# A convolution block on eight cores: the last squares precede the output roundings, the last gate chunk follows the LayerNorm sums, and most output low parts move to VectorE

## The chip, the cores and the metric

The kernel runs on all 8 cores of one Trainium2 chip. Each core takes 256 of the 2048 tokens and reads the weights for itself; the cores don't talk to each other. The metric is the device time of the slowest core, in microseconds (us).

## What is computed

Depth is 1, so only the Conformer convolution mixer (mixer 0) runs, with D = 1024 and an inner width of E = 2048:

```
hn = rmsnorm(x, norm_g)
u = hn @ w_in                          # 1024 x 6144
a, b, gate = split(u, 3)
v = a * sigmoid(b)
v = causal_dwconv(v, w_dw) + b_dw      # 31 taps, per channel
v = layernorm(v, ln_g, ln_b)           # over the 2048 channels
x = x + (silu(v) * silu(gate)) @ w_out # 2048 x 1024
out = rmsnorm(x, final_g)
```

## The kernel before

Channels lie on the partitions, tokens on the free axis. TensorE multiplies the 48 blocks of 128 columns of `w_in` ("chunks", in the order ORDER: sigmoid part B, part A, now and then a gate G; the last ten chunks, 38 to 47, are gates) and then the 16 row blocks of `w_out` (chunks 48 to 63, blocks k = 0 to 15). A chunk's weights come by DMA into one of six slots of `w_raw`. Most chunks are "split": ScalarE rounds the weight to a high part `w_hi` (`make_hi`, line 364), VectorE or POOL takes the low part `w_lo` as the rest (`make_lo`, lines 493 and 691), and three products (high by high, high by low, low by high) replace one full fp32 product. Both parts live in seven slots, which TensorE frees. The chunks marked FULL, the first one and the last ten gates, are multiplied as fp32 straight from `w_raw` (line 732). All output chunks are split; their activations `y` are split too (`split_y`).

Five engines run written-out queues, and semaphores order them. Within a queue nothing overtakes.

- SyncE issues the weight loads in order (`load_w`, line 332). Load i waits until the user of chunk i - 6 is done with the slot: the matmul for a FULL chunk, the low part for a split one.
- ScalarE drains chunks out of PSUM (`drain`, line 380 for gates), makes high parts three chunks ahead (LOOK), makes 14 of the 31 taps as products for POOL, and squares the convolution's results by pairs of blocks (`square`, line 414). The first six gates are stored raw and take their silu in one instruction at the end (line 447).
- VectorE does 17 taps (line 543), merges POOL's sum (line 514), and makes most low parts. After the convolution it computes the variance (595), its diagonal (599) and epsilon (603), and then nine groups of `y` (Y_GROUPS: blocks 0, 1, then pairs): take the mean off (606), scale (611), gate (618), `split_y` (623). ScalarE does the swish between scale and gate (461) and the high part of y (469).
- POOL sums ScalarE's products, makes low parts of the output blocks listed in POOL_LO, and does the reciprocal square roots by a power (697, 702).
- TensorE multiplies the chunks (`project`), adds up mean and square over the channels with a matrix of constants (`add_sums`, lines 757 and 761, pairs 0 to 7), spreads the reciprocal root over the partitions (777), and runs the output (790): 12 blocks over all four accumulators, then the last four blocks accumulator by accumulator, and for each accumulator residual, norm and store.

In the kernel before, ScalarE's queue from the last input chunk on is: drain of chunk 47, square of pair 6, `make_hi` of output blocks 3 to 6 (chunks 51 to 54; EARLY is 55), silu of the raw gates, square of pair 7, square of the mean (450), diagonal (455), then the groups of y, with one further high part after each group from the third on. VectorE makes a low part at the same places (blocks 7 to 15), and POOL makes blocks 0 to 2, then the power, then blocks 3 to 6. TensorE's queue is: chunk 47, sums of pairs 6 and 7, spread, output.

Of the kernel before, what the change touches and what calls it, by code (L numbers as in the profile page):

```python
# [16 lines left out]
P = 128  # L17
# [29 lines left out]
RAW, SPLIT, PROD, PACC, SQ, UBANKS = 6, 7, 4, 6, 4, 4  # L47
POOL_LO = tuple(range(SPLIT))
POOL_LO_FIRST = 3
SHIFT_PAIRS = 2  # L50
# [31 lines left out]
SPLIT_CHUNKS = [i for i in range(N_ALL) if not FULL[i]]  # L82
EARLY = SPLIT_CHUNKS[nth_split(N_IN) + SPLIT - 1] + 1


# [75 lines left out]
SQUARE_STEP = [max(step_of(centered_at(p)) + 1, step_of(centered_at(0)) + 1 + p) for p in range(PAIRS)]  # L161
SUM_STEP = [step + 1 for step in SQUARE_STEP]
assert SHIFT_STEP + 2 <= step_of(CONV_AT[TAP, CENTER_PAIRS, 0, 0]) < N_IN


def conv_block_kernel(nc, xT, x_rows, ident_in, vec_in, w_dw, final_g, w_in, w_out, out):
# [4 lines left out]
    with ctx:  # L171
# [186 lines left out]
        def _(act):  # L358
# [68 lines left out]
            for i in range(N_IN):  # L427
# [7 lines left out]
                for p in range(PAIRS):  # L435
                    if SQUARE_STEP[p] == i:
                        square(p)
            drain(N_IN - 1)
            products(ACT_UNTIL[N_IN - 1], 2 * ACT_TAPS * PAIRS)
            for p in range(PAIRS - 1):  # L440
                if SQUARE_STEP[p] >= N_IN:
                    square(p)
            for i in range(N_IN + LOOK, EARLY):
                make_hi(i)

            act.wait_ge(gate_ready, RAW_GATES)
            nc.scalar.activation(gate[:, 0:RAW_GATES * TOK], gate[:, 0:RAW_GATES * TOK], ACT.Silu).then_inc(raw_silu, 1)
            square(PAIRS - 1)
            act.wait_ge(square_used, PAIRS)
            nc.scalar.activation(msq[:, :], bc_ps[:, 0:TOK], ACT.Square).then_inc(mean_sq, 1)  # L450

            act.wait_ge(var_col, TILES)
            act.wait_ge(v_rstd, 1)
            for t in range(TILES):
                nc.scalar.activation(diag[:, t * P:(t + 1) * P], ident[:, :], ACT.Copy, scale=v_r[:, t:t + 1])\
                  .then_inc(v_diag, 1)

            def swish(g):
# [13 lines left out]
            for g in range(len(Y_GROUPS)):  # L472
                if g + 1 < len(Y_GROUPS):
                    swish(g + 1)
                split_y(g)
                if g >= 2 and EARLY + g - 2 < N_ALL:
                    make_hi(EARLY + g - 2)
            for i in range(EARLY + len(Y_GROUPS) - 2, N_ALL):
                make_hi(i)
            for t in range(TILES):  # L480
# [6 lines left out]
        def _(dve):  # L487
# [143 lines left out]
            for g in range(len(Y_GROUPS)):  # L631
                apply_gate(g)
                if g + 2 < len(Y_GROUPS):
                    if g + 4 < len(Y_GROUPS):
                        take_mean_off(g + 4)
                    scale(g + 2)
                split_y(g)
                if g >= 2 and EARLY + g - 2 < N_ALL:
                    make_lo(EARLY + g - 2)
            for i in range(EARLY + len(Y_GROUPS) - 2, N_ALL):  # L640
                make_lo(i)

# [20 lines left out]
        def _(pool):  # L663
# [29 lines left out]

            for k in POOL_LO[:POOL_LO_FIRST]:
                make_lo(N_IN + k)
            pool.wait_ge(v_eps_set, 1)
            nc.gpsimd.tensor_tensor(v_r, v_eps, half4[:, 0:TILES], ALU.pow).then_inc(v_rstd, 1)
            for k in POOL_LO[POOL_LO_FIRST:]:
                make_lo(N_IN + k)
            for t in range(TILES):  # L700
# [4 lines left out]
        def _(pe):  # L705
# [12 lines left out]
            last.then_inc(x_bc, 1)  # L718

            def project(i):  # L720

# [4 lines left out]
                if FULL[i]:  # L726
                    wait_loaded(pe, i)
                    for k in range(KD):
                        if i == 0 and k % KX == 0:
                            pe.wait_ge(h_set, k // KX + 1)  # L730
                        at = (i % RAW) * D + k * P
                        last = nc.tensor.matmul(to, w_raw[:, at:at + P], hk(h, k, lo), start=k == 0, stop=k == KD - 1)  # L732
                else:
                    wait_lo(pe, i)
                    for k in range(KD):
                        if i == SPLIT_CHUNKS[0] and k % KX == 0:
                            pe.wait_ge(h_lo_set, k // KX + 1)
                        for n, (w, hp) in enumerate(((w_hi, h_hi), (w_hi, h_lo), (w_lo, h_hi))):
                            last = nc.tensor.matmul(to, stationary(w, i, k), hk(hp, k, lo),  # L739
                                                    start=k == 0 and n == 0, stop=k == KD - 1 and n == 2)  # L740
# [23 lines left out]

            for i in range(N_IN):
                project(i)
                if i == SHIFT_STEP:
                    sum_for_shift()
                for p in range(PAIRS):
                    if SUM_STEP[p] == i:  # L770
                        add_sums(p)
            for p in range(PAIRS):
                if SUM_STEP[p] >= N_IN:
                    add_sums(p)
            pe.wait_ge(v_diag, TILES)
            for t in range(TILES):
                last = nc.tensor.matmul(col_ps[:, t * P:(t + 1) * P], ones[:, :], diag[:, t * P:(t + 1) * P],
                                        start=True, stop=True)
            last.then_inc(v_bc, 1)

# [75 lines left out]
```

## Time and profile before

| | us |
|---|---|
| median of 2 runs (294.83 to 295.68) | 295.25 |
| the profiled execution | 295.59 |
| its span on the slowest core (2) | 293.7 |
| TensorE busy | 240.3 (82%) |
| VectorE busy | 226.5 (77%) |
| ScalarE busy | 187.9 (64%) |
| POOL busy | 182.9 (62%) |

The span runs from the first to the last instruction of a core. Busy time is an average over stages with different limits. In the tables L790 is line 790 of the kernel, PE is TensorE, PEld its weight load, DVE VectorE, ACT ScalarE, SP SyncE. An arrow in brackets names what ended the idle time of the engine before the instruction. Rows of consecutive matmuls overlap, so the distance between their starts is what one costs.

### The profile page before, as it was taken

Reading aid. Unit: us, or ns where it says so; the run is one execution under the profiler, and the core shown is the slowest. Engines: PE = TensorE matmul, PEld = TensorE weight load, DVE = VectorE, ACT = ScalarE, POOL = GpSimd, SP = SyncE. Lnnn points to the kernel's source line nnn. Section 1 sums busy time; section 2 is a strip of 40 time slices with the busy share of each in tenths; the row PEclk is TensorE's granted clock in tenths of the full one; section 3 lists DMA queues with packets and bytes.
Section 4 is the critical chain, followed back from the end, with each engine's and each line's share of the span. In section 5 each row is a group of like instructions: output and inputs, shape, how many; then the busy total and the mean of one; then the engine's idle time right before and its main releaser. Section 6 shows DMA issues by size and latency. Waiting matters only on the chain.

```text
span 293.7 us, 4010 instructions; the slowest of 8 cores (288.3 to 293.7 us)
## 1 busy us (share of the span) xinstructions
PE 240.3 (82%) x1344; PEld 217.3 (74%) x1344; DVE 226.5 (77%) x426; ACT 187.9 (64%) x366; POOL 182.9 (62%) x135
## 2 busy tenths in 40 slices
PE   0179999999893799966999999799942199999991
PEld 0158999999783699956999987688821178888880
DVE  0487589898997989896999999999802899973033
ACT  2438389796968977969887969863154457751020
POOL 1500029999999999999999999999300930000000
PEclk9999999999999599995999999988875568888886
DMA  7954984443364442443344025244272388200012
GB/s 153 282 201 117 253 276 146 144 139 90 132 154 134 142 135 85 143 145 101 116 142 143 3 73 147 68 145 142 73 198 88 99 253 289 78 0 1 0 65 80
DMA packets 11254, 37.98 MB, mean 129 GB/s; under 512 B 1376, under 2 KB 1632, under 8 KB 11232
## 3 DMA queue, kind: packets, MB, share of 16 engines
q1 hardware_dynamic: 11232, 37.71, 42.8%
q8 instruction: 11, 0.18, 0.3%
q14 instruction: 11, 0.09, 0.1%
HBM read 36.66 MB, written 1.05 MB: 128 GB/s over the span
## 4 chain that ended last, share of the span: by engine, by line
PE 40%; issue 26%; POOL 13%; ACT 9%; DMA 5%; DVE 4%; SPq 1%; DVEq 0%; POOLq 0%; ACTq 0%
PE u L790 16%; PE u L732 11%; POOL pacc L681 9%; PE u L739 9%; POOL pacc L686 3%; ACT prod L408 3%; PE bc_ps L761 3%; DMA x_sb<-xT_dram 3%; DMA w_raw<-w_out_dram 3%; ACT w_hi L364 1%; PE bc_ps L757 1%; ACT pacc L408 1%; ACT sq L414 1%; ACT pacc L405 1%; DVE conv L618 1%
## 5 line engine op out<-in xcount | busy, mean ns | idle before, releaser
L681 POOL TENSOR_TENSOR pacc<-pacc,prod 128x512 f32<-128x512 f32 x96 | 143.8, 1533 | 27.1 <-ACT prod L408 27.1
L543 DVE SCALAR_TENSOR_TENSOR acc<-v,wdw,acc 128x256 f32<-128x256 f32 x256 | 103.9, 481 | 0.0
L408 ACT ACTIVATE prod<-v,wdw 128x256 f32<-128x256 f32 x192 | 83.9, 500 | 20.6 <-POOL pacc L681 20.3
L739 PE MATMUL u<-h_hi,w_hi 128*128 128x286 f32 (+1 forms) x296 | 89.5, 303 | 1.8 <-DVE w_lo L493 1.7
L739 PE MATMUL u<-h_lo,w_hi 128*128 128x286 f32 (+1 forms) x296 | 87.6, 296 | 0.0
L739 PE MATMUL u<-h_hi,w_lo 128*128 128x286 f32 (+1 forms) x296 | 87.4, 295 | 0.0
L493 DVE TENSOR_TENSOR w_lo<-w_raw,w_hi 128x1024 fp32r<-128x1024 f32 x46 | 66.6, 1452 | 17.5 <-ACT w_hi L364 17.5
L364 ACT ACTIVATE w_hi<-w_raw 128x1024 fp32r<-128x1024 f32 x53 | 55.1, 1048 | 7.9 <-DMA w_raw<-w_out_dram 3.9
L739 PEld LDWEIGHTS u<-h_hi,w_hi 128*128 128x128 f32 x296 | 57.0, 193 | 2.9 <-issue 2.6
L739 PEld LDWEIGHTS u<-h_lo,w_hi 128*128 128x128 f32 x296 | 56.9, 192 | 0.3
L739 PEld LDWEIGHTS u<-h_hi,w_lo 128*128 128x128 f32 x296 | 56.8, 192 | 0.0
L732 PE MATMUL u<-h,w_raw 128*128 128x256 f32 (+1 forms) x176 | 45.5, 425 | 0.9 <-DVE h L576 0.9
L732 PEld LDWEIGHTS u<-h,w_raw 128*128 128x128 f32 x176 | 37.5, 214 | 8.0 <-issue 1.1
L790 PE MATMUL u<-w_hi,y_hi 128*128 128x512 f32 x64 | 28.4, 444 | 5.5 <-DVE y_lo L623 5.5
L702 POOL TENSOR_TENSOR stat<-stat 128x1 f32<-128x1 f32 x2 | 1.1, 548 | 51.0 <-DVE stat L652 51.0
L790 PE MATMUL u<-w_lo,y_hi 128*128 128x512 f32 x64 | 28.1, 439 | 0.0
L790 PE MATMUL u<-w_hi,y_lo 128*128 128x512 f32 x64 | 28.1, 439 | 0.0
L761 PE MATMUL bc_ps<-sq,ones_e 128*128 128x256 f32 x32 | 10.9, 474 | 13.3 <-ACT sq L414 13.3
L790 PEld LDWEIGHTS u<-w_hi,y_hi 128*128 128x128 f32 x64 | 14.3, 223 | 8.6 <-issue 5.7
L691 POOL TENSOR_TENSOR w_lo<-w_raw,w_hi 128x1024 fp32r<-128x1024 f32 x7 | 16.7, 2407 | 4.6 <-ACT w_hi L364 4.6
L761 PEld LDWEIGHTS bc_ps<-sq,ones_e 128*128 128x128 f32 x32 | 7.0, 231 | 16.0 <-ACT sq L414 15.0
L790 PEld LDWEIGHTS u<-w_hi,y_lo 128*128 128x128 f32 x64 | 14.3, 224 | 2.9
(64 smaller groups left out, 194.8 us busy)
## 6 DMA issues: line engine op xcount, KB each, us to landing
w_raw<-w_in_dram SPq DMA_DIRECT2D x48, 512.0 KB, 4.1
w_raw<-w_out_dram SPq DMA_DIRECT2D x16, 512.0 KB, 4.5
x_sb<-xT_dram SPq DMA_DIRECT2D x4, 288.0 KB, 6.2
rows<-x_rows_dram SPq DMA_DIRECT2D x2, 512.0 KB, 8.9
out_dram<-rows SPq DMA_DIRECT2D x4, 256.0 KB, 2.1
fin_g<-final_g_dram SPq DMA_DIRECT2D x1, 512.0 KB, 7.4
wdw<-w_dw_dram SPq DMA_DIRECT2D x1, 248.0 KB, 8.6
ident<-ident_dram SPq DMA_DIRECT2D x1, 64.0 KB, 8.5
```

What stands on the lines that cost most here:

```text
L364: nc.scalar.activation(part(w_hi, nth_split(i) % SPLIT, D), part(w_raw, i % RAW, D), ACT.Copy)\
L405: nc.scalar.activation(dst, tap(c, k), ACT.Identity, scale=weight(c, k), bias=bdw[:, c:c + 1])\
L408: nc.scalar.activation(dst, tap(c, k), ACT.Copy, scale=weight(c, k)).then_inc(prod_ready, 1)
L493: nc.vector.tensor_tensor(part(w_lo, slot, D), part(w_raw, i % RAW, D), part(w_hi, slot, D).bitcast(f32), ALU.subtract).then_inc(lo_set, 1)
L543: nc.vector.scalar_tensor_tensor(out=a, in0=tap(c, k), scalar=weight(c, k), in1=a, op0=ALU.mult, op1=ALU.add)\
L681: nc.gpsimd.tensor_tensor(total, total, part(prod, fill % PROD, 2 * TOK), ALU.add)\
L686: nc.gpsimd.tensor_tensor(total[:, 0:TOK], total[:, 0:TOK], total[:, TOK:2 * TOK], ALU.add)\
L691: nc.gpsimd.tensor_tensor(part(w_lo, slot, D), part(w_raw, i % RAW, D), part(w_hi, slot, D).bitcast(f32), ALU.subtract).then_inc(lo_set_po ...
L732: last = nc.tensor.matmul(to, w_raw[:, at:at + P], hk(h, k, lo), start=k == 0, stop=k == KD - 1)
L739: last = nc.tensor.matmul(to, stationary(w, i, k), hk(hp, k, lo), start=k == 0 and n == 0, stop=k == KD - 1 and n == 2)
L761: last = nc.tensor.matmul(sq_bc, ones_e[:, :], part(sq, 2 * (p % SQ) + side, TOK), start=False, stop=p == PAIRS - 1 and side == 1, skip_gr ...
L790: last = nc.tensor.matmul(u[2 * t + b][:, :], yp[:, k * TOK + t * P:k * TOK + (t + 1) * P], w[:, at:at + BANK], start=k == 0 and n == 0, s ...
```

## The change

- POOL_LO shrinks from output blocks 0 to 6 to blocks 0 to 3, all ahead of POOL's power; blocks 4 to 15 go to VectorE. EARLY and POOL_LO_FIRST are gone.
- ScalarE: the drain of chunk 47 leaves its place; both last squares come right behind the loop; then high part 51, the square of the mean, the silu of the raw gates, the diagonal, high part 52, and only then the drain of chunk 47. The high parts of blocks 5 to 15 follow the groups of y by the table HI_AFTER_Y, VectorE's low parts by LO_AFTER_Y.
- TensorE: the sums of pairs 6 and 7 come ahead of chunk 47, and the spread (now `spread_rstd`) lies inside chunk 47, ahead of its seventh step of eight (RSTD_K = 6).

```diff
@@ -45,8 +45,10 @@
 ACT_STEP, DVE_STEP = 3.3, 3.3
 LOOK = 3
 RAW, SPLIT, PROD, PACC, SQ, UBANKS = 6, 7, 4, 6, 4, 4
-POOL_LO = tuple(range(SPLIT))
-POOL_LO_FIRST = 3
+POOL_LO = (0, 1, 2, 3)
+HI_AFTER_Y = ((), (5, 6), (7, 8), (9, 10), (11,), (12, 13), (14,), (15,), ())
+LO_AFTER_Y = ((), (4, 5), (6, 7), (8,), (9, 10), (11,), (12, 13), (14,), (15,))
+RSTD_K = 6
 SHIFT_PAIRS = 2
 CENTER_PAIRS = 3
 MERGE_AT = 8
@@ -80,8 +82,6 @@
 
 
 SPLIT_CHUNKS = [i for i in range(N_ALL) if not FULL[i]]
-EARLY = SPLIT_CHUNKS[nth_split(N_IN) + SPLIT - 1] + 1
-
 
 def lo_on_pool(i):
     return i >= N_IN and i - N_IN in POOL_LO
@@ -160,6 +160,7 @@
 SHIFT_STEP = step_of(CONV_AT[MERGE, SHIFT_PAIRS - 1, 0, 1]) + 1
 SQUARE_STEP = [max(step_of(centered_at(p)) + 1, step_of(centered_at(0)) + 1 + p) for p in range(PAIRS)]
 SUM_STEP = [step + 1 for step in SQUARE_STEP]
+assert FULL[N_IN - 1] and all(N_IN + k in SPLIT_CHUNKS for k in range(BLOCKS))
 assert SHIFT_STEP + 2 <= step_of(CONV_AT[TAP, CENTER_PAIRS, 0, 0]) < N_IN
 
 
@@ -435,25 +436,24 @@
                 for p in range(PAIRS):
                     if SQUARE_STEP[p] == i:
                         square(p)
-            drain(N_IN - 1)
             products(ACT_UNTIL[N_IN - 1], 2 * ACT_TAPS * PAIRS)
-            for p in range(PAIRS - 1):
+            for p in range(PAIRS):
                 if SQUARE_STEP[p] >= N_IN:
                     square(p)
-            for i in range(N_IN + LOOK, EARLY):
-                make_hi(i)
+            make_hi(N_IN + LOOK)
+            act.wait_ge(square_used, PAIRS)
+            nc.scalar.activation(msq[:, :], bc_ps[:, 0:TOK], ACT.Square).then_inc(mean_sq, 1)
 
             act.wait_ge(gate_ready, RAW_GATES)
             nc.scalar.activation(gate[:, 0:RAW_GATES * TOK], gate[:, 0:RAW_GATES * TOK], ACT.Silu).then_inc(raw_silu, 1)
-            square(PAIRS - 1)
-            act.wait_ge(square_used, PAIRS)
-            nc.scalar.activation(msq[:, :], bc_ps[:, 0:TOK], ACT.Square).then_inc(mean_sq, 1)
 
             act.wait_ge(var_col, TILES)
             act.wait_ge(v_rstd, 1)
             for t in range(TILES):
                 nc.scalar.activation(diag[:, t * P:(t + 1) * P], ident[:, :], ACT.Copy, scale=v_r[:, t:t + 1])\
                   .then_inc(v_diag, 1)
+            make_hi(N_IN + LOOK + 1)
+            drain(N_IN - 1)
 
             def swish(g):
                 act.wait_ge(scaled, g + 1)
@@ -473,10 +473,8 @@
                 if g + 1 < len(Y_GROUPS):
                     swish(g + 1)
                 split_y(g)
-                if g >= 2 and EARLY + g - 2 < N_ALL:
-                    make_hi(EARLY + g - 2)
-            for i in range(EARLY + len(Y_GROUPS) - 2, N_ALL):
-                make_hi(i)
+                for k in HI_AFTER_Y[g]:
+                    make_hi(N_IN + k)
             for t in range(TILES):
                 for b in range(2):
                     act.wait_ge(summed, 2 * t + b + 1)
@@ -635,10 +633,8 @@
                         take_mean_off(g + 4)
                     scale(g + 2)
                 split_y(g)
-                if g >= 2 and EARLY + g - 2 < N_ALL:
-                    make_lo(EARLY + g - 2)
-            for i in range(EARLY + len(Y_GROUPS) - 2, N_ALL):
-                make_lo(i)
+                for k in LO_AFTER_Y[g]:
+                    make_lo(N_IN + k)
 
             dve.wait_ge(fin_in, 16)
             nc.vector.tensor_scalar(fin_g[:, :], fin_g[:, :], float(D) ** 0.5, None, op0=ALU.mult).then_inc(fin_scaled, 1)
@@ -691,12 +687,10 @@
                 nc.gpsimd.tensor_tensor(part(w_lo, slot, D), part(w_raw, i % RAW, D),
                                         part(w_hi, slot, D).bitcast(f32), ALU.subtract).then_inc(lo_set_pool, 1)
 
-            for k in POOL_LO[:POOL_LO_FIRST]:
+            for k in POOL_LO:
                 make_lo(N_IN + k)
             pool.wait_ge(v_eps_set, 1)
             nc.gpsimd.tensor_tensor(v_r, v_eps, half4[:, 0:TILES], ALU.pow).then_inc(v_rstd, 1)
-            for k in POOL_LO[POOL_LO_FIRST:]:
-                make_lo(N_IN + k)
             for t in range(TILES):
                 pool.wait_ge(row_eps_set, t + 1)
                 nc.gpsimd.tensor_tensor(row_r[:, t:t + 1], row_eps[:, t:t + 1], half4[:, 0:1], ALU.pow).then_inc(row_rstd, 1)
@@ -716,6 +710,14 @@
                 last = nc.tensor.matmul(bc_ps[:, n * XC:(n + 1) * XC], ones[0:XC, :], diag[0:XC, n * XC:(n + 1) * XC],
                                         start=True, stop=True)
             last.then_inc(x_bc, 1)
+
+            def spread_rstd():
+
+                pe.wait_ge(v_diag, TILES)
+                for t in range(TILES):
+                    last = nc.tensor.matmul(col_ps[:, t * P:(t + 1) * P], ones[:, :], diag[:, t * P:(t + 1) * P],
+                                            start=True, stop=True)
+                last.then_inc(v_bc, 1)
 
             def project(i):
 
@@ -728,6 +730,8 @@
                     for k in range(KD):
                         if i == 0 and k % KX == 0:
                             pe.wait_ge(h_set, k // KX + 1)
+                        if i == N_IN - 1 and k == RSTD_K:
+                            spread_rstd()
                         at = (i % RAW) * D + k * P
                         last = nc.tensor.matmul(to, w_raw[:, at:at + P], hk(h, k, lo), start=k == 0, stop=k == KD - 1)
                 else:
@@ -762,7 +766,7 @@
                                             start=False, stop=p == PAIRS - 1 and side == 1, skip_group_check=True)
                 last.then_inc(square_used, 1)
 
-            for i in range(N_IN):
+            for i in range(N_IN - 1):
                 project(i)
                 if i == SHIFT_STEP:
                     sum_for_shift()
@@ -770,13 +774,9 @@
                     if SUM_STEP[p] == i:
                         add_sums(p)
             for p in range(PAIRS):
-                if SUM_STEP[p] >= N_IN:
+                if SUM_STEP[p] >= N_IN - 1:
                     add_sums(p)
-            pe.wait_ge(v_diag, TILES)
-            for t in range(TILES):
-                last = nc.tensor.matmul(col_ps[:, t * P:(t + 1) * P], ones[:, :], diag[:, t * P:(t + 1) * P],
-                                        start=True, stop=True)
-            last.then_inc(v_bc, 1)
+            project(N_IN - 1)
 
             def wait_y(k):
 
```

## Rows read from the trace of the kernel before

**Rows 1.** The list of cores: us from first to last instruction, granted clock.
```profile
core 2: 293.7 us, clock 0.884
...
core 4: 291.6 us, clock 0.856
```

**Rows 2.** Core 2's chain of waits from 203 us: start us, us, what.
```profile
203.33 1.05 PE bc_ps L761 x4
204.38 8.42 PE u L732 x32
213.18 7.37 DMA w_raw<-w_out_dram
...
221.54 1.47 ACT gate L447
...
223.58 2.09 PE bc_ps L761 x4
...
228.91 1.23 PE col_ps L777 x4
...
235.61 45.56 PE u L790 x168
```

**Rows 3.** Core 2's ScalarE timeline: start us, us, what, idle before and releaser.
```profile
218.56 1.06 ACT L364 ACTIVATE w_hi<-w_raw 128x1024 fp32r<-128x1024 f32 x1 [2.95 <-DMA w_raw<-w_out_dram]
220.58 1.06 ACT L364 ACTIVATE w_hi<-w_raw 128x1024 fp32r<-128x1024 f32 x1 [0.96 <-DMA w_raw<-w_out_dram]
...
222.91 0.61 ACT L414 ACTIVATE sq<-conv 128x512 f32<-128x512 f32 x1
```

**Rows 4.** Core 2's VectorE timeline.
```profile
211.40 0.76 DVE L514 TENSOR_TENSOR conv<-acc,pacc 128x256 f32<-128x256 f32 x2
...
226.56 0.29 DVE L599 SCALAR_TENSOR_TENSOR diag<-var_bc,ident 128x128 f32<-128x128 f32 x1
...
231.26 1.72 DVE L618 TENSOR_TENSOR conv<-conv,gate 128x256 f32<-128x256 f32 x1 [0.34 <-ACT conv L461]
232.90 0.67 DVE L606 TENSOR_TENSOR conv<-conv,bc_ps 128x512 f32<-128x512 f32 x1
...
239.09 0.41 DVE L623 TENSOR_TENSOR y_lo<-conv,y_hi 128x256 fp32r<-128x256 f32 x1
...
241.82 1.22 DVE L493 TENSOR_TENSOR w_lo<-w_raw,w_hi 128x1024 fp32r<-128x1024 f32 x1
...
287.50 0.69 DVE L649 TENSOR_TENSOR rows<-u,rows 128x512 f32<-128x512 f32 x1 [1.93 <-PE u L790]
```

**Rows 5.** Core 2's POOL timeline.
```profile
210.02 2.36 POOL L691 TENSOR_TENSOR w_lo<-w_raw,w_hi 128x1024 fp32r<-128x1024 f32 x1 [3.95 <-ACT w_hi L364]
...
228.04 9.64 POOL L691 TENSOR_TENSOR w_lo<-w_raw,w_hi 128x1024 fp32r<-128x1024 f32 x4
```

**Rows 6.** Core 2's TensorE timeline: first and last of 181 consecutive rows.
```profile
238.71 0.43 PE L790 MATMUL u<-w_hi,y_lo 128*128 128x512 f32 x1
...
285.98 0.43 PE L790 MATMUL u<-w_hi,y_lo 128*128 128x512 f32 x1
```

**Rows 7.** Stretches, core 2 then core 4: us, engines' busy us, PEclk, DMA, GB/s.
```profile
236.00:238.00 2.00, 2.00 (x6) 1.54 (x6) 2.00 (x2) 0.00 (x0) 1.69 (x1) 0.50 0.51 80
...
250.00:260.00 10.00, 10.00 (x40) 8.32 (x39) 8.33 (x12) 6.71 (x10) 0.00 (x0) 0.81 0.17 54
...
210.00:215.00 5.00, 5.00 (x21) 4.24 (x20) 4.22 (x12) 1.33 (x2) 1.05 (x2) 0.81 0.17 45
...
240.00:250.00 10.00, 10.00 (x36) 8.04 (x35) 9.64 (x14) 6.59 (x11) 1.04 (x1) 0.78 0.90 190
250.00:260.00 10.00, 10.00 (x45) 8.27 (x45) 9.28 (x14) 7.15 (x12) 0.00 (x0) 1.00 0.64 233
```

**Rows 8.** Core 4's ScalarE timeline.
```profile
212.78 0.38 ACT L380 ACTIVATE gate<-u 128x256 f32<-128x256 f32 x1 [4.97 <-PE u L732]
```

**Rows 9.** Core 0's chain of waits.
```profile
217.07 6.97 DMA w_raw<-w_out_dram
```

## The prediction, made before the changed kernel ran

> **What bounds the kernel now.** I read the list of cores, the chain of waits, the timelines of the engines and the stretches, in this order. The list of cores [rows 1] says that core 2 sets the span and core 4 is 2.1 us behind it, so a gain must hold on both kinds of core. The chain of waits of core 2 [rows 2] then shows the stage that matters. TensorE ends the last input chunk at 212.80 (204.38 plus 8.42), and the first output matmul starts at 235.61. These 22.8 us hold the end of the LayerNorm: a DMA of w_out (7.37), the late silu of the raw gates (1.47), the last square, its sums on TensorE (2.09), mean square, reciprocal root on POOL, diag, the spread over the partitions (1.23), then scale, swish, gate and split. ScalarE's timeline [rows 3] tells why a DMA stands in a chain of statistics: the last square is queued behind two high parts of w_out (218.56 and 220.58, line 364) that wait for their loads, and behind the gate silu. Its input was ready much earlier: VectorE's last merge ends at 212.16 [rows 4]. So some 10.7 us (222.91 [rows 3] less 212.16) are a wait in a queue, not work. POOL [rows 5] starts four low parts at 228.04, and until 237.68 VectorE is slowed: a gate product of 128x256 takes 1.72 us, where a subtraction of the same shape takes 0.41 once POOL has ended [rows 4]. From 235.61 on TensorE is the bound: 181 records from 238.71 to 285.98 give 0.2626 us a matmul without a hole [rows 6]. The granted clock there is 0.81 of full speed on core 2, and 0.50 (the 1.2 GHz level) at its start [rows 7].
>
> **The change, part by part, on core 2.** The yardstick is this execution: a span of 293.7 and a time of 295.59, so 1.9 us lie outside the span; the median of the runs is 295.25, 0.3 lower.
>
> (1) The two squares go ahead of high parts 51 to 54 and the gate silu, and TensorE does the sums of pairs 6 and 7 before chunk 47. Chunk 46 ends half way through the piece from 204.38, at 208.6 [rows 2]. One kind of sum of a pair costs 1.05 us at this clock [rows 2]. ScalarE drains chunk 46 (0.3), makes high part 50 (1.0) as before and then squares pair 6 (0.5, a little less than the row's 0.61 as starts overlap [rows 3]), by 210.4; TensorE has used it by 211.5. The mean of pair 7 waits for the merge: 212.2 to 213.25. Its square runs beside it, and its sums end at 214.3. Before, they ended at 225.67 (223.58 plus 2.09). Gain 11.4.
>
> (2) From there to the spread: before, 225.67 to 228.91, 3.2 us (msq, variance, diag, POOL's power, diag on ScalarE). The gate silu (1.47) now fits while VectorE and POOL work. New beside it is POOL's low part 51: its high part comes behind the square, at 213.8, so POOL is busy to 216.2 (2.36 each [rows 5]). The two diag products of line 599 (0.29 each [rows 4]) would start at 215.3; both their inputs are in SBUF, as with the 1.72 us product. The trace doesn't show them under POOL, so the cost lies between 0 and 0.9 (to 216.2). I take 0.9, as that product is the nearest row, and POOL's power can't start before 216.2 either. Spread at 218.45. Six of eight steps of chunk 47 (4.2 us a chunk, two in 8.42 [rows 2]) end at 217.45 and are covered by this chain; if the chain were shorter they would cost up to the difference, 0.
>
> (3) Chunk 47 is thus hidden but for its last quarter. The spread takes 1.23 at clock 0.50 and, scaled to 0.81, 0.76: 219.2. Two steps more (1.05) end chunk 47 at 220.2. Call this point T. On ScalarE the high part 52 and then the drain of chunk 47 stand ahead of the first swish: drain 0.3 (0.38 with its overlap [rows 8]), swish 0.6 (at most the 0.61 of the square, which is wider [rows 3]), gate product 0.4, mean and scale of the group after next 1.3 (0.67 each), low part 0.4 [rows 4]: the first output matmul at T plus 3.0, 223.2. Without the two steps and the drain it would be 1 us earlier. Gain so far 235.6 less 223.2, 12.4.
>
> (4) Loads. Chunk 53 reuses the slot of chunk 47, so its load goes from 212.8 to T, and 54 to 57 stand behind it on SP's queue: five at once where four were (57 no longer waits for POOL's 230.4). ScalarE makes 53 and 54 after y group 1, and swish 3 and the split of group 2 are queued behind them; VectorE's low part 53 holds the gate of group 2 in the same way. Before, 54's high part started 7.8 us after chunk 47 ended (220.58 against 212.80); at that, and with high part 1.0, swish 1.1, split 0.6 and low part 0.7, y group 2 is ready at T plus 11.2. TensorE has two blocks ahead of it, 24 matmuls or 6.3 us, and wants it at T plus 9.3. Stall 1.9. If the clock falls to 0.50 in the 3 us hole, the first matmuls are slow instead. On core 2 that cost 1.5 (the stage took 51.9, from 235.61 to 287.5, for 192 by 0.2626, 50.4); core 4's mean of 0.78 in 240 to 250 is 4.4 us at 0.50 and the rest at 1.00 [rows 7], which beside 0.81 cost 1.7. The stall then goes. So I take 1.9 in either case, with 0 as the lower end. Five loads in place of four may add a quarter of 7.8, 2.0.
>
> (5) VectorE's twelve low parts, 52 to 63: it did nine, and has three more at 1.2 [rows 4]. A group of y costs it four passes of 0.67 and one or two low parts, 5.1 us at most, while TensorE needs 6.3 for the two blocks of a group. Nothing more, as long as that holds. High parts 55 on wait for slots that TensorE frees one per 3.15 us, seven blocks ahead, as before.
>
> Output stage: 50.4 plus 1.9, from 223.2: 275.5. Before, it ended at 287.5, when VectorE took its last sum [rows 4], and the tail to 293.7 was 6.2. New span 281.7, time 283.6.
>
> **Rivals.** *The clock of the other half.* Cores 0, 1, 4 and 5 run at 0.81 up to their hole and at 1.00 (the 2.4 GHz level) after it; cores 2, 3, 6 and 7 stay at 0.81; core 4 and core 2 stand for them [rows 7]. On core 4, ScalarE drains chunk 46 at 212.78 [rows 8]; the same steps put its sums at 217.75, T at 222.8 and the output at 225.8. At clock 1.00 its stage is short (50.4 by 0.81 is 41) and it ends before core 2. If the long hole was what gave it 1.00, it now stays at 0.81: 225.8 plus 52.3 plus 6.2, span 284.3, time 286.2. For it: the hole is what lies between the two levels. Against it: a hole as long left core 2 at 0.81, so the level may follow time alone. The Trainium skill, "TensorE: Matmul & The Clock Gate", section "Seeing it yourself", tells of a peak-current limiter that holds a die at 13/16 of the clock as long as a heavy matmul load on its cores lasts; by that rule a filled hole would keep 0.81 everywhere and the time would be this rival's, by mine it is 283.6. The trace agrees with the 0.81 but has half of each die at 1.00 at the end.
>
> *The loads hold the stage.* Item 4 grows: each us by which 54 lands later is a us of stall. At 2.0 more the time is 285.6, at 5.7 more 289.3. For it: core 0's slowest load took as long, 6.97 [rows 9], so core 2's 7.37 is no accident of one core. Against it: the same 7.37 is already in the sum.
>
> *VectorE takes the end (the other side).* POOL banks four low parts ahead of the stage and not seven, so if a group of y costs VectorE over 6.3 us in its ping-pong with ScalarE, the stage goes at VectorE's pace. It ends later than before from 7.8 us a group (12 us over eight groups); at 8.6 the time would be 302. Against it: VectorE, with one low part a group, was busy 8.33 of the 10 us from 250 [rows 7], in which it ran twelve passes, three groups, while TensorE used three blocks, half as much.
>
> *The change does not do what it says*: were the square still behind a load, the hole would stay and the time be 293 to 296. ahead of the squares ScalarE's new order has only high part 50, which the old order makes there too, so little speaks for it.
>
> **Numbers.** Likeliest case, 283.6: 0.53. Clock rival, 286.2: 0.27. Loads by over 2 us: 0.10, a quarter of it past 289.3. VectorE's pace: 0.03 slower, 0.02 within. No effect: 0.02. All cores at 1.00, some 277: 0.03. The low end is 283.6 less the wait for POOL (0.9) and the stall (1.9), 280.8; the high end is the clock rival with 2.0 us of loads, 288.2. A difference of 2% (289.3 and 301.2) is about what a measurement can tell from none: faster 0.90, same 0.07, slower 0.03.
>
> **What would show it.** The last square starts at the last merge, within 0.1; no ScalarE wait for w_out ahead of the mean square; POOL idle while VectorE gates; the first output matmul near 223 on core 2 and 226 on core 4; one wait for y's low part at the third block, under 2 us; clock of core 4 after 245 at 1.00 or 0.81. The prediction is wrong if output matmuls wait for weights, if two or more groups of y come late, or if the sums end later than 215.

## The result, and the profile after

| | before | after |
|---|---|---|
| median of all runs, us | 295.26 (10 runs, 293.09 to 296.29) | 282.93 (11 runs, 278.02 to 285.78) |
| ratio, 95% interval | | 0.9471, 0.9385 to 0.9557 |
| profiled execution, span on the slowest core | 295.59, 293.7 (core 2) | 283.27, 281.5 (core 6) |

The change makes the kernel faster. The ratio rests on the executions in which neither half of the chip lagged behind the other (after, two: 278.02 and 280.74), which is why it gives 279.6 us (0.9471 by 295.26) and the median of all eleven is 282.93. The 279.6 is below the range's low end of 280.8, so the forecast of 283.6 missed. The profiled execution alone, 283.27, would have met it; the two differ by what the list of cores shows. The list of cores after the change, the first core of each pair:

```profile
core 0: 280.5 us, clock 0.910
...
core 2: 272.9 us, clock 0.951
...
core 4: 273.9 us, clock 0.950
...
core 6: 281.5 us, clock 0.912
```

Cores 0, 1, 6 and 7 have spans 4.5 to 8.6 us longer than cores 2 to 5 (280.5 to 281.5 against 272.9 to 276.0), at a lower granted clock. The stretches tell when; first core 6, then core 4 (columns as in [rows 7]):

```profile
176.00:186.00 10.00, 8.05 (x38) 6.77 (x37) 10.00 (x27) 9.99 (x24) 10.00 (x10) 1.00 0.49 157
...
190.00:200.00 10.00, 10.00 (x40) 8.48 (x39) 10.00 (x27) 6.04 (x14) 10.00 (x10) 0.81 0.42 130
...
235.00:245.00 10.00, 10.00 (x40) 8.34 (x39) 8.11 (x12) 6.33 (x10) 0.00 (x0) 0.81 0.96 326
250.00:260.00 10.00, 10.00 (x40) 8.33 (x39) 7.97 (x10) 4.26 (x6) 0.00 (x0) 0.81 0.00 1
...
190.00:200.00 10.00, 10.00 (x48) 8.79 (x47) 10.00 (x28) 6.50 (x14) 10.00 (x10) 1.00 0.51 152
...
235.00:245.00 10.00, 10.00 (x45) 8.29 (x45) 8.43 (x12) 7.95 (x12) 0.00 (x0) 1.00 0.96 311
```

Core 6 falls from 1.00 (2.4 GHz) to 0.81 after 186 and stays there; core 4 has 1.00 both in 190 to 200 and in its output stage. In the execution of before, the cores that were at 0.81 to the end were 2, 3, 6 and 7, and the others had 0.81 up to their hole [rows 7].

Now the end of the LayerNorm. Core 6's chain of waits after the change, which answers to [rows 2]:

```profile
213.10 1.06 PE bc_ps L765 x4
...
217.96 0.82 PE col_ps L718 x4
218.77 1.06 PE u L736 x4
...
220.23 7.16 DMA w_raw<-w_out_dram
...
230.84 38.08 PE u L790 x144
```

And its timelines: ScalarE, VectorE, POOL and TensorE in turn, which answer to [rows 3 to 6]:

```profile
211.74 0.63 ACT L415 ACTIVATE sq<-conv 128x512 f32<-128x512 f32 x1 [1.72 <-DVE conv L512]
212.28 1.04 ACT L365 ACTIVATE w_hi<-w_raw 128x1024 fp32r<-128x1024 f32 x1
214.19 0.38 ACT L445 ACTIVATE msq<-bc_ps 128x256 f32<-128x256 f32 x1 [0.87 <-PE bc_ps L765]
...
227.41 1.06 ACT L365 ACTIVATE w_hi<-w_raw 128x1024 fp32r<-128x1024 f32 x1 [1.46 <-DMA w_raw<-w_out_dram]
...
210.96 0.74 DVE L512 TENSOR_TENSOR conv<-acc,pacc 128x256 f32<-128x256 f32 x2
...
215.06 0.83 DVE L597 SCALAR_TENSOR_TENSOR diag<-var_bc,ident 128x128 f32<-128x128 f32 x1
...
215.82 0.28 DVE L597 SCALAR_TENSOR_TENSOR diag<-var_bc,ident 128x128 f32<-128x128 f32 x1
...
220.76 0.43 DVE L616 TENSOR_TENSOR conv<-conv,gate 128x256 f32<-128x256 f32 x1 [1.20 <-ACT conv L461]
...
275.25 0.69 DVE L645 TENSOR_TENSOR rows<-u,rows 128x512 f32<-128x512 f32 x1 [1.93 <-PE u L790]
...
213.39 2.35 POOL L687 TENSOR_TENSOR w_lo<-w_raw,w_hi 128x1024 fp32r<-128x1024 f32 x1 [1.46 <-ACT w_hi L365]
...
222.87 0.52 PE L790 MATMUL u<-w_hi,y_hi 128*128 128x512 f32 x1 [3.04 <-DVE y_lo L621]
...
230.84 0.52 PE L790 MATMUL u<-w_hi,y_hi 128*128 128x512 f32 x1 [1.41 <-DVE y_lo L621]
```

The last square now waits for VectorE's last merge (it starts at 211.74, the merge ends at 211.70) and for no load. The mean square waits for TensorE's sums. POOL has ended when VectorE gates, and the gate product takes 0.43 where it took 1.72 [rows 4]. From the end of the last merge to the first output matmul it is 222.87 less 211.70, 11.2 us, where it was 235.61 less 212.16, 23.5 us [rows 2, 4].

### The profile page after: what moved, and what is told of

The parts are those of the page before. It is cut to its first block, busy times and chain, and to the rows that moved or that the text cites. A ratio compares the mean times of both kernels' runs of the same rounds, so it can differ in the third digit from the quotient of the medians.

```text
span 281.5 us, 4010 instructions; the slowest of 8 cores (272.9 to 281.5 us)
## 1 busy us (share of the span) xinstructions
PE 238.7 (85%) x1344; PEld 215.9 (77%) x1344; DVE 226.6 (80%) x429; ACT 188.1 (67%) x366; POOL 176.1 (63%) x132
## 3 DMA queue, kind: packets, MB, share of 16 engines
HBM read 36.66 MB, written 1.05 MB: 134 GB/s over the span
## 4 chain that ended last, share of the span: by engine, by line
PE 29%; issue 25%; DVE 23%; POOL 10%; ACT 6%; DMA 5%; SPq 1%; DVEq 0%; POOLq 0%; ACTq 0%
DVE acc L541 17%; PE u L790 14%; PE u L743 8%; POOL pacc L677 6%; POOL pacc L682 3%; PE u L736 3%; DMA w_raw<-w_out_dram 3%; DMA x_sb<-xT_dram 2%; ACT prod L409 2%; PE bc_ps L765 2%; ACT w_hi L365 2%; DVE w_lo L491 1%; DVE conv L512 1%; PE bc_ps L761 1%; DVE acc L538 1%
## 5 line engine op out<-in xcount | busy, mean ns | idle before, releaser
L491 DVE TENSOR_TENSOR w_lo<-w_raw,w_hi 128x1024 fp32r<-128x1024 f32 x49 | 70.3, 1441 | 15.4 <-ACT w_hi L365 15.4
L736 PE MATMUL u<-h,w_raw 128*128 128x256 f32 (+1 forms) x176 | 46.1, 427 | 0.9 <-DVE h L574 0.9
L790 PEld LDWEIGHTS u<-w_lo,y_hi 128*128 128x128 f32 x64 | 14.0, 219 | 2.8
L765 PE MATMUL bc_ps<-sq,ones_e 128*128 128x256 f32 x32 | 10.1, 444 | 6.6 <-ACT sq L415 6.6
L682 POOL TENSOR_TENSOR pacc<-pacc 128x256 f32<-128x256 f32 x16 | 15.3, 979 | 0.0
```

What stands on the lines that cost most here:

```text
L491: nc.vector.tensor_tensor(part(w_lo, slot, D), part(w_raw, i % RAW, D), part(w_hi, slot, D).bitcast(f32), ALU.subtract).then_inc(lo_set, 1)
L682: nc.gpsimd.tensor_tensor(total[:, 0:TOK], total[:, 0:TOK], total[:, TOK:2 * TOK], ALU.add)\
L765: last = nc.tensor.matmul(sq_bc, ones_e[:, :], part(sq, 2 * (p % SQ) + side, TOK), start=False, stop=p == PAIRS - 1 and side == 1, skip_gr ...
L790: last = nc.tensor.matmul(u[2 * t + b][:, :], yp[:, k * TOK + t * P:k * TOK + (t + 1) * P], w[:, at:at + BANK], start=k == 0 and n == 0, s ...
```

## The experiments

Two theories stood. **A**: the time comes from the length of the chain between the last merge and the first output matmul, at a clock that doesn't depend on the order of the work. **B**: the hole in TensorE's work ahead of the output (the time in which it waits for the first y) decides whether a pair of cores has 0.81 or 1.00 after it, so part of the gain or loss is clock. The profiled execution after already speaks against B: all eight cores have the same idle time of 3.04 us just ahead of their first output matmul, and the ones that have 1.00 behind it (2 to 5) had 1.00 in 190 to 200 too, the others 0.81. The runs were on three chips, each beside the kernel before on the same chip. On which chip the result above was measured the record does not say; its mean clocks (0.91, 0.87, 0.95) are those of the first chip's runs.

### First chip: each part alone

Undo the move of chunk 47 (it runs ahead of the last sums, and is drained at its old place; the spread is behind the sums):

```diff
+            drain(N_IN - 1)
             products(ACT_UNTIL[N_IN - 1], 2 * ACT_TAPS * PAIRS)
...
             make_hi(N_IN + LOOK + 1)
-            drain(N_IN - 1)
...
-                        if i == N_IN - 1 and k == RSTD_K:
-                            spread_rstd()
...
-            for i in range(N_IN - 1):
+            for i in range(N_IN):
...
-                if SUM_STEP[p] >= N_IN - 1:
+                if SUM_STEP[p] >= N_IN:
                     add_sums(p)
-            project(N_IN - 1)
+            spread_rstd()
```

> The changed kernel with its TensorE part undone: chunk 47 goes back ahead of the last sums, the spread follows the sums, and ScalarE drains chunk 47 ahead of the squares. Theory A (the wait of the last square in ScalarE's queue was the cost, chunk 47 only fills a hole): the last sums end 3 us later (near 217 on a core at clock 0.81), but the loads of blocks 5 to 9 start 6 us earlier, so the first output matmul is about 1.3 us later and the wait for y at the third block (1.4 to 1.8 us) is gone: time within 1 us of the changed kernel. Theory B (hiding chunk 47 is worth its own length): 3 to 4.2 us slower than the changed kernel.

Measured: median 284.44 (before on this chip 295.19). The profiled execution had all eight cores at 0.81 up to the end, mean clock 0.902 or 0.903. Core 0, stretches, and then its first output matmul on TensorE's timeline:

```profile
240.00:250.00 10.00, 10.00 (x40) 8.31 (x39) 7.27 (x10) 6.63 (x10) 0.00 (x0) 0.81 0.46 145
250.00:260.00 10.00, 10.00 (x40) 8.31 (x39) 8.35 (x10) 4.26 (x6) 0.00 (x0) 0.81 0.00 1
```

```profile
223.75 0.77 PE L788 MATMUL u<-w_hi,y_hi 128*128 128x512 f32 x1 [3.23 <-DVE y_lo L621]
```

A hole of 3.23 us, longer than the 3.04 of after, and no core came out of it at 1.00. So the length of the hole does not order the levels, which speaks against B, though weakly: all eight cores had 0.81 ahead of the hole too. No core waits for y at the third block.

Give POOL its late low parts back (blocks 4 to 6, behind the power):

```diff
-POOL_LO = (0, 1, 2, 3)
+POOL_LO = tuple(range(7))
+POOL_LO_FIRST = 4
...
-LO_AFTER_Y = ((), (4, 5), (6, 7), (8,), ...
+LO_AFTER_Y = ((), (), (7,), (8,), ...
...
-            for k in POOL_LO:
+            for k in POOL_LO[:POOL_LO_FIRST]:
...
+            for k in POOL_LO[POOL_LO_FIRST:]:
+                make_lo(N_IN + k)
```

> The changed kernel with its low-part move undone: POOL makes the low parts of blocks 4 to 6 again, behind its power. Theory A (POOL slows VectorE's two-input passes while it runs): block 4 at 217 to 219.5 misses the first gate product, blocks 5 and 6 (226 to 231) hit the gate and the split of y group 2, so the wait at the third block grows by 1 to 2 us and the time with it. Theory B (POOL's low parts were the main brake of the y groups): 4 us slower, as the three slowed passes before cost 4.4 us.

Measured: median 284.41. In its profile the wait at the third block did not grow: four of the eight cores have one, of 0.30 to 1.70 us.

Take the two small waits away that after still has: chunk 47's drain goes behind the first swish, and high and low parts of blocks 5 on come one group of y later, so that no high part that waits for a load stands ahead of group 2:

```diff
-HI_AFTER_Y = ((), (5, 6), (7, 8), (9, 10), (11,), (12, 13), (14,), (15,), ())
-LO_AFTER_Y = ((), (4, 5), (6, 7), (8,), (9, 10), (11,), (12, 13), (14,), (15,))
+HI_AFTER_Y = ((), (), (5, 6), (7, 8), (9, 10), (11,), (12, 13), (14,), (15,))
+LO_AFTER_Y = ((), (4,), (5, 6), (7,), (8, 9), (10, 11), (12,), (13, 14), (15,))
...
             make_hi(N_IN + LOOK + 1)
-            drain(N_IN - 1)
...
             swish(0)
+            drain(N_IN - 1)
```

> The changed kernel with two places changed on ScalarE: the drain of chunk 47 follows the first swish instead of preceding it, and the high parts of blocks 5 and 6 follow the third group of y instead of the second (the later ones shift by one group, VectorE's low parts too). Theory A (the third block waits for y because swish and split are queued behind high parts that wait for loads): first output matmul 0.8 us earlier, no wait at the third block, 2 to 3 us faster than the changed kernel. Theory B (the loads themselves hold the output stage): the wait moves to block 5 or 6 and the time is within 0.8 us.

Measured: median 280.70. Its profile holds the plainest test of B, as two cores have the same hole and different clocks behind it. TensorE's timeline, core 0 and core 2, and then the stretches of the same two:

```profile
221.87 0.52 PE L790 MATMUL u<-w_hi,y_hi 128*128 128x512 f32 x1 [2.17 <-DVE y_lo L621]
...
225.53 0.52 PE L790 MATMUL u<-w_hi,y_hi 128*128 128x512 f32 x1 [2.18 <-DVE y_lo L621]
```

```profile
230.00:240.00 10.00, 10.00 (x40) 8.31 (x39) 9.90 (x15) 8.78 (x13) 0.00 (x0) 0.81 1.00 358
240.00:250.00 10.00, 10.00 (x39) 8.31 (x39) 8.57 (x11) 6.01 (x9) 0.00 (x0) 0.81 0.49 157
...
230.00:240.00 10.00, 10.00 (x40) 8.27 (x40) 9.90 (x14) 8.75 (x13) 0.00 (x0) 0.84 0.98 311
240.00:250.00 10.00, 10.00 (x46) 8.27 (x45) 9.32 (x12) 6.70 (x11) 0.00 (x0) 1.00 0.87 302
```

Core 2 goes from 0.81 to 1.00 late in the stretch 230 to 240, in the middle of a busy output stage, more than 10 us after its hole; core 0 does not. So the hole did not decide it. Core 2 had been at 0.81 from 140 on, like core 4 in the kernel before, and came back to 1.00 all the same behind a short hole. The wait at the third block is gone in all eight cores.

Before with POOL's low parts moved alone (blocks 4 to 15 on VectorE, in places that fit the old order of high parts):

```diff
-POOL_LO = tuple(range(SPLIT))
+POOL_LO = (0, 1, 2, 3)
+LO_AFTER_Y = ((), (4, 5), (6, 7), (8,), (9,), (10,), (11,), (12,), (13, 14, 15))
...
-                if g >= 2 and EARLY + g - 2 < N_ALL:
-                    make_lo(EARLY + g - 2)
-            for i in range(EARLY + len(Y_GROUPS) - 2, N_ALL):
-                make_lo(i)
+                for k in LO_AFTER_Y[g]:
+                    make_lo(N_IN + k)
...
-            for k in POOL_LO[:POOL_LO_FIRST]:
+            for k in POOL_LO:
...
-            for k in POOL_LO[POOL_LO_FIRST:]:
-                make_lo(N_IN + k)
```

> The kernel before with the low-part move alone: POOL makes blocks 0 to 3 and then its power, VectorE blocks 4 to 15; ScalarE's and TensorE's order stays. Theory A: the gate product and the split ahead of the first output matmul lose their slow-down (1.3 and 1.0 us), so 2 to 2.5 us faster than before, 291 to 293. Theory B (the clock, not the order, made the gain of the change): no more than 1 us, and a gain only in cores whose granted clock is higher.

Measured: median 292.78, 2.4 below before. One execution of it has both clocks and the old queue of ScalarE, so it shows what the clock does to the wait that the change removes. ScalarE's timeline, core 1 (1.00), then core 2 (0.81):

```profile
210.67 1.06 ACT L365 ACTIVATE w_hi<-w_raw 128x1024 fp32r<-128x1024 f32 x1 [0.81 <-DMA w_raw<-w_out_dram]
...
214.24 0.61 ACT L415 ACTIVATE sq<-conv 128x512 f32<-128x512 f32 x1
...
216.04 1.06 ACT L365 ACTIVATE w_hi<-w_raw 128x1024 fp32r<-128x1024 f32 x1 [1.55 <-DMA w_raw<-w_out_dram]
218.54 1.06 ACT L365 ACTIVATE w_hi<-w_raw 128x1024 fp32r<-128x1024 f32 x1 [1.45 <-DMA w_raw<-w_out_dram]
...
220.88 0.61 ACT L415 ACTIVATE sq<-conv 128x512 f32<-128x512 f32 x1
```

Both cores end the last merge at nearly the same time (210.51 and 211.02, VectorE sets it), but at 1.00 TensorE is done with chunk 47 earlier (its drain starts at 207.07, on core 2 at 211.69), the loads land earlier, and the last square waits 3.7 us (214.24 less 210.51) and not 9.9 (220.88 less 211.02). So a pair at 1.00 has less to win.

On this chip the clock changed from execution to execution, so the medians above mix levels, and the cores' spans are compared at equal mean clock. The cores whose mean clock says 0.81 from 190 or so to the end (0.88 to 0.89 before, 0.90 to 0.92 after) had a mean span of 292.1 before and 281.1 after (24 spans each): 11.0 less. Those at 1.00 in the output (0.927 to 0.938, and 0.944 to 0.965) had 281.9 (30 spans) and 274.4 (48): 7.5 less. The four edits, sorted in the same way (an execution of chunk 47 first at 291.03 had two cores at a mean clock of 0.81, which fit neither column and are left out, as are the cores at some 0.87):

| mean span, us (spans) | 0.81 to the end | 1.00 in the output |
|---|---|---|
| before | 292.1 (24) | 281.9 (30) |
| low parts only | 289.8 (20) | 279.5 (28) |
| chunk 47 first | 282.2 (12) | 274.1 (14) |
| POOL keeps 4 to 6 | 281.7 (16) | 275.2 (14) |
| after | 281.1 (24) | 274.4 (48) |
| fewer waits | 278.7 (10) | 272.3 (18) |

Low parts alone gain 2.3 to 2.4 at either level, as A said. Chunk 47 first lies 1.1 above after at 0.81 and 0.3 below at 1.00, far from B's 3 to 4.2. With POOL's three low parts back the spans are 0.6 and 0.8 above, less than A's 1 to 2 and far from B's 4. Fewer waits gain 2.4 and 2.1, within A's 2 to 3.

### Second chip: ScalarE's new order alone, the place of the spread, and a further step

Only ScalarE's new order (squares, mean square and diagonal ahead of the high parts, and these by the table HI_AFTER_Y), with chunk 47 ahead of the sums, POOL's seven low parts and the power after the third, as before. To the first experiment's edit comes:

```diff
-POOL_LO = (0, 1, 2, 3)
+POOL_LO = tuple(range(7))
+POOL_LO_FIRST = 3
...
-LO_AFTER_Y = ((), (4, 5), (6, 7), (8,), ...
+LO_AFTER_Y = ((), (), (7,), (8,), ...
...
-            for k in POOL_LO:
+            for k in POOL_LO[:POOL_LO_FIRST]:
...
+            for k in POOL_LO[POOL_LO_FIRST:]:
+                make_lo(N_IN + k)
```

> The kernel before with ScalarE's new order alone: the squares, the square of the mean and the diagonal go ahead of the high parts of blocks 4 to 15; chunk 47 stays ahead of the sums and POOL makes blocks 0 to 6 with its power after the third. Theory A (the wait of the last square behind loads was the cost): spans of 283.5 to 285 on cores that run at 0.81 from 190 on (292.1 on average before) and 275.5 to 277 on cores at 1.00 (281.9 before); the last sums end 4 to 5 us after the last merge whatever the clock. Theory B (the three parts only work together, as POOL's late low parts then hit the first gate product): 287 or more at 0.81.

Measured: 283.54, ratio 0.9689 (0.9655 to 0.9722). Core 0's gate product on VectorE, POOL's low parts beside it, and the first output matmul, from the timelines:

```profile
222.72 1.97 DVE L617 TENSOR_TENSOR conv<-conv,gate 128x256 f32<-128x256 f32 x1 [0.34 <-ACT conv L462]
...
219.75 4.66 POOL L688 TENSOR_TENSOR w_lo<-w_raw,w_hi 128x1024 fp32r<-128x1024 f32 x2
...
226.37 0.77 PE L791 MATMUL u<-w_hi,y_hi 128*128 128x512 f32 x1 [4.77 <-DVE y_lo L622]
```

ScalarE's new order carries most of the gain: the first output matmul comes 12.8 to 15.0 us after the last merge, where it was 21.4 to 25.2 in the profile of before. What the squares and what the high parts' new places give was not measured apart. POOL's low parts hold the first gate product as they did before, and theory B's 287 or more did not come. The spans that A forecast for the first chip's two clocks can't be held against this chip, as every core changed between the levels here.

After with the spread behind all of chunk 47:

```diff
-                        if i == N_IN - 1 and k == RSTD_K:
-                            spread_rstd()
...
             project(N_IN - 1)
+            spread_rstd()
```

> The changed kernel with the spread behind the whole of chunk 47 instead of ahead of its seventh step. Theory A (six of the eight steps and the chain of the variance end within 0.7 us of each other, so the place makes little difference): within 0.7 us of the changed kernel at equal clock (281.1 on average at 0.81, 274.4 at 1.00). Theory B (the spread inside the chunk hides the chunk's end and the drain): 1.0 to 1.5 us slower.

Measured: 279.34, ratio 0.9564 (0.9537 to 0.9591). The place inside the chunk brings nothing: with the spread behind it the drain of chunk 47 is out of the way, and the first output matmul comes 10.2 to 11.0 us after the last merge (10.9 to 12.0 in the profile of after). After itself was not run on this chip.

The kernel with fewer waits, and the first group of y split right behind its gate product instead of after the mean and scale of later groups, with POOL's fourth low part behind the power:

```diff
                 apply_gate(g)
+                if g == 0:
+                    split_y(g)
...
-                split_y(g)
+                if g:
+                    split_y(g)
...
-            for k in POOL_LO:
+            for k in POOL_LO[:3]:
                 make_lo(N_IN + k)
...
+            make_lo(N_IN + POOL_LO[3])
```

> The kernel with fewer waits (drain behind the first swish, high parts of blocks 5 and 6 behind the third group) and two more moves: the first group's split comes right behind its gate product on VectorE and ScalarE, ahead of mean and scale of later groups, and POOL's low part of block 3 follows its power. Theory A (each step between spread and first output matmul is on the path): first output matmul 1.2 to 1.8 us earlier, spans of 277.2 at 0.81 and 270.8 at 1.00 (278.7 and 272.3 with fewer waits alone). Theory B (y of the next blocks becomes late and the wait only moves): within 0.5 us of it.

Measured: 277.42, ratio 0.9497 (0.9449 to 0.9545), the lowest of all. Core 4, TensorE's timeline:

```profile
220.11 0.47 PE L797 MATMUL u<-w_hi,y_hi 128*128 128x512 f32 x1 [1.74 <-DVE y_lo L624]
226.73 0.47 PE L797 MATMUL u<-w_hi,y_hi 128*128 128x512 f32 x1 [0.53 <-DVE y_lo L624]
```

The hole is 1.74 us where after has 3.04, and the first output matmul comes 8.6 to 9.9 us after the last merge. Half a microsecond comes back as a wait for group 2 of y at the third block, in every core.

### Third chip: after and its parts side by side

Spans of different executions, sorted by clock, do not settle differences of 1 us. Four kernels, those of above, ran again beside each other on a chip whose times agree more closely.

> The changed kernel itself, to be compared with its parts on one chip. Theory A (the order set the gain, the clock of the output stage only moves both kernels): 10 to 12.5 us below before where most cores run at 0.81 in the output stage, 7 to 8 below where they run at 1.00. Theory B (the shorter hole changes the clock): its cores show 1.00 after 240 us clearly more often than those of the kernel before.

> Chunk 47 ahead of the sums again, the rest as changed, on the same chip as the changed kernel. Theory A: within 1.2 us of it (0.3 less at 1.00 and 1.1 more at 0.81 so far). Theory B (chunk 47's place is worth its length): 3 us or more above it.

> The kernel with fewer waits (drain behind the first swish, high parts of blocks 5 and 6 behind the third group of y) on the same chip as the changed kernel. Theory A: 2 to 2.6 us below it, as at equal clock before. Theory B (that was the draw of the clock): within 0.7 us.

> The low-part move alone on the same chip as the changed kernel. Theory A: 2.0 to 2.6 us below before and 5 to 9 above the changed kernel. Theory B (no part of its own): within 0.7 us of before.

| | median us | ratio | last merge to first output matmul, us, eight cores |
|---|---|---|---|
| before (profile of the first table) | 291.80 | | 21.4 to 25.2 |
| low parts only | 289.91 | 0.9923 (0.9894 to 0.9952) | 17.6 to 21.1 |
| chunk 47 first | 282.34 | 0.9680 (0.9654 to 0.9705) | 12.4 to 12.9 |
| after | 280.57 | 0.9610 (0.9587 to 0.9633) | 10.9 |
| fewer waits | 279.38 | 0.9570 (0.9552 to 0.9588) | 10.2 |

The last column is the start of the first output matmul less the end of the last merge in each core's timelines. It orders the kernels as the times do. After is 11.2 us below before on this chip. The move of chunk 47 is worth 1.8 us, a little more than theory A had allowed; the two small waits are worth 1.2, less than the 2 to 2.6 expected. One of the two was not there on this chip: no core of after waits for y at the third block, so what the edit could save ahead of the output was 10.9 less 10.2, 0.7. Low parts alone gain 2.2 us (0.9923 of 291.80). But chunk 47 first (0.9680) and ScalarE's new order alone (0.9689, second chip) differ only by these low parts and agree within their intervals, and on the first chip three of the low parts were worth 0.6 to 0.8, so on top of ScalarE's new order they are worth under 1 us, if anything.

The split that was measured: ScalarE's order 0.9689, with the low parts 0.9680, with chunk 47 moved 0.9610. The further step, 0.9497, lies wholly below after's interval, though on another chip.

## Why the prediction was wrong, point by point

**(1) The squares.** The mechanism held: the last square starts 0.04 after the last merge, and core 6's sums end at 214.16 (213.10 plus 1.06), forecast for core 2 214.3. The size is partly luck. Core 6's merge ended 0.46 sooner than core 2's did before, and counted from the merge the sums took 2.46 where 2.1 was forecast (the mean's four matmuls took 1.34, from 211.76 to 213.10, and not 1.05).

**(2) To the spread.** Held, with one term mis-sized: POOL's low part cost the two diag products 0.55 (0.83 where the second took 0.28), not the 0.9 taken. Spread at 217.96, forecast 218.45: from the sums' end 3.8, forecast 4.15, so that this error nearly cancels that of item 1. The product started at 215.06 and ended 0.15 after POOL's low part did (213.39 plus 2.35). The Trainium skill, "SBUF — State Buffer", section "Who interferes with whom", says that a VectorE instruction with two SBUF inputs contends with a GpSimd instruction that reads SBUF; this row agrees, as does the gate product of 1.97 in the kernel with ScalarE's new order alone, which ends 0.28 after POOL's pair.

**(3) Chunk 47.** Held at this clock: its end at 219.83, forecast 220.2, the first output matmul 3.04 later at 222.87, forecast 223.2 (from the merge 11.2, forecast 11.0). That the place of the spread inside the chunk has a use, as item 3 assumed, didn't hold: behind the chunk it costs nothing.

**(4) The loads.** One wait at the third block, as forecast, of 1.41 and not 1.9, on core 6; the load that makes it took 7.16, near the 7.37 of before. Core 3 has one of 0.58, the other six cores none. Core 1 shows the other case of the item: no such wait, but a granted clock of 0.62 in its first matmuls (225 to 230), and its stage, from the first output matmul to VectorE's last sum, took 52.03 us against core 6's 52.38. Core 0, at 0.81, had neither and took 51.10 (274.15 less 223.05), so the 1.9 that the item took in either case fits only the slowest cores. Loads by over 2 us did not come in this execution.

**(5) VectorE's pace.** Held: no group of y past the third block was late. From the first output matmul to VectorE's last sum core 6 took 52.38 us (275.25 less 222.87), forecast 50.4 plus 1.9. That the sum fits so well is luck in part: core 0's 51.10 without a wait is 0.7 over the 50.4, and core 6's wait 0.5 under the 1.9.

**The step that failed: the clock of the output stage.** The forecast charged the stage at 0.2626 us a matmul, 0.81 of full speed, because core 2 had it in the one profiled execution, and took for granted that some core has it in every execution. It gave the opposite, "All cores at 1.00, some 277", 0.03. The level is not a property of the kernel. Each pair of cores had its own, from execution to execution: 1.00 in the output, 0.81 from about 190 to the end, or 0.81 from about 80 and back at 1.00 from about 240 (the traces show the three kinds, and a mean clock after of some 0.95, 0.91 and 0.87 tells them apart where there is no trace). Of the eleven times after, eight had a pair at 0.81 to the end by its mean clock, and lie at 282.67 to 285.78; the three without one are 278.02, 280.63 and 280.74, and 278.02 had every pair at 1.00. On the first chip six of seven executions of before had a pair at 0.81 to the end (293.77 to 296.69), and the one without took 285.9. So 283.6 is about what the kernel takes where a pair stays at 0.81, and the forecast gain of 12.0 us (295.59 to 283.6) compares with 11.0 at equal clock above and 11.2 on the third chip. Where all stay at 1.00 the gain is 7.9 (285.9 to 278.02, one execution of each), as the loads land earlier and the square had waited less. The ratio sets executions of after without such a pair against executions of before that mostly had one; that is where its further 4 us come from. That the executions of before in that comparison had one is read from their times (293.09 to 296.29); only the profiled one shows it core by core.

**The clock rival** (286.2) fell in its cause: equal holes had both levels behind them, cores 2 to 5 of the profiled execution had 1.00 ahead of theirs too, and with fewer waits core 2, at 0.81 on both sides of a hole of 2.18, was back at 1.00 by 240. Its price came close once, and no trace shows why: in the execution of 285.78 one pair had a mean clock of 0.82, below the three kinds. The Trainium skill, "TensorE: Matmul & The Clock Gate", section "Seeing it yourself", has the limiter take a whole die to 13/16 and hold it while the load lasts. The 0.81 agrees; that it is the die, and that it lasts with the load, does not: in one execution after, cores 0 and 1 had 0.91 and cores 2 and 3 of the same die 0.95, and core 2 of the kernel with fewer waits left 0.81 with TensorE busy for all 10.00 of 10 us. What picks the pair and the moment is still open.

## What to carry to other kernels

An in-order queue that mixes a chain's last step with roundings that wait for loads makes the chain wait for the loads: put the chain's step first, and measure the distance from its last input to its first user, which on the third chip ordered the kernels as the times did. Where cores of one execution show two granted clocks, forecast each level, and ask what share of executions has which, before taking one execution's level as the kernel's. A faster engine upstream can shrink the wait that is being removed, so the gain differs by clock too.

## What the runs showed of the hardware that was not expected

The granted clock came in pairs of cores (0 and 1, 2 and 3, 4 and 5, 6 and 7), whose two mean clocks differ by at most 0.011 in the executions of after and in those of before on the first chip, while cores of one die differ by up to 0.09. The two levels at the end were worth 10.2 us before (292.1 less 281.9) and 6.7 after (281.1 less 274.4) to a core. The second and third chips were steadier: there before took 291.93 to 292.92 and, one of 299.61 aside, 291.42 to 292.57, with mean clocks of 0.83 to 0.87 (of the changed kernels one execution each of two lay far out, 291.29 with ScalarE's new order alone and 297.97 with the low parts alone), and in the profiled executions of the changed kernels there every core changed between 0.81 and 1.00.
